# A two-block transformer pass on one core: copies ahead of exponents in the latent attention, and three other moves of weight work

**Profiler page.** One profiled execution on the slowest core, in us unless ns is written; L12 is line 12 of the kernel. 1 busy time (PEld: TensorE's weight loads), 2 busy tenths in 40 slices (PEclk: granted clock), 3 DMA queues, 4 the chain that ended last, 5 costly groups with the idle time before them and its releaser, 6 DMA issues.

```text
span 3912.4 us, 48733 instructions
## 1 busy us (share of the span) xinstructions
PE 3755.3 (96%) x19696; PEld 2926.7 (75%) x19696; DVE 2063.1 (53%) x3222; ACT 1441.0 (37%) x2373; POOL 87.0 (2%) x135
## 2 busy tenths in 40 slices
PE   7999999999998899999999999999999999999999
PEld 6787888888755557887767677688876666867887
DVE  4554555554633336556886544544478765345444
ACT  4333332222344333334344443422234445433222
POOL 0000000000000000001000000000010000000000
PEclk9999999999999999999999999999999999999999
DMA  6331533423110013333232032233232212323331
GB/s 211 104 98 47 160 109 100 135 81 119 50 46 22 17 57 100 97 97 102 86 95 76 28 113 93 75 105 97 88 109 79 87 54 83 107 70 95 96 97 57
DMA packets 395692, 346.16 MB, mean 88 GB/s; under 512 B 12048, under 2 KB 357648, under 8 KB 395344
## 3 DMA queue, kind: packets, MB, share of 16 engines
q1 hardware_dynamic: 388512, 321.71, 27.0%
q0 software_dynamic: 6960, 21.34, 2.0%
HBM read 330.96 MB, written 2.10 MB: 85 GB/s over the span
## 4 chain that ended last, share of the span: by engine, by line
PE 82%; DVE 10%; ACT 5%; issue 2%; DMA 1%; POOL 0%; ACTq 0%; DVEq 0%; POOLq 0%
PE ps L456 53%; PE ps L467 4%; PE ps L469 4%; PE ps L468 4%; DVE WL L418 2%; ACT WH L410 1%; PE ps L2532 1%; PE ps L2510 1%; PE ps L805 1%; PE ps L2119 1%; PE ps L2132 1%; DVE arena_m L2777 1%; PE ps L689 1%; PE ps L3215 1%; PE ps L3216 1%
## 5 line engine op out<-in xcount | busy, mean ns | idle before, releaser
L418 DVE TENSOR_TENSOR WL<-ring,WH 128x2048 fp32r<-128x2048 f32 (+4 forms) x245 | 498.1, 2033 | 356.9 <-ACT WH L410 356.4
L410 ACT CAST WH<-ring 128x2048 fp32r<-128x2048 f32 (+4 forms) x245 | 415.4, 1696 | 432.5 <-PE ps L456 319.1
L456 PE MATMUL ps<-MH,WH 128*128 128x512 f32 x976 | 381.6, 391 | 10.3 <-DVE WL L418 10.3
L456 PE MATMUL ps<-ML,WH 128*128 128x512 f32 x976 | 381.2, 391 | 0.0
L456 PE MATMUL ps<-MH,WL 128*128 128x512 f32 x976 | 380.9, 390 | 0.0
L456 PE MATMUL ps<-IH,WH 128*128 128x512 f32 (+1 forms) x892 | 330.5, 371 | 7.6 <-DVE modv L838 3.2
L456 PE MATMUL ps<-IL,WH 128*128 128x512 f32 (+1 forms) x892 | 327.1, 367 | 0.0
L456 PE MATMUL ps<-IH,WL 128*128 128x512 f32 (+1 forms) x892 | 326.3, 366 | 0.0
L467 PE MATMUL ps<-MH,WH 128*128 128x512 f32 x768 | 322.9, 420 | 0.0
L469 PE MATMUL ps<-MH,WL 128*128 128x512 f32 x768 | 302.7, 394 | 0.0
L468 PE MATMUL ps<-ML,WH 128*128 128x512 f32 x768 | 301.6, 393 | 0.0
(11 more groups left out here) (348 smaller groups left out, 6934.7 us busy)
## 6 DMA issues: line engine op xcount, KB each, us to landing
ring<-in_w_in SPq DMA_DIRECT2D x62, 1024.0 KB, 5.1
ring<-in_w_ada SPq DMA_DIRECT2D x48, 1024.0 KB, 8.0
ring<-in_ffn_w_up SPq DMA_DIRECT2D x88, 512.0 KB, 5.0
ring<-in_w_gu SPq DMA_DIRECT2D x88, 512.0 KB, 5.0
ring<-in_ffn_w_down SPq DMA_DIRECT2D x28, 768.0 KB, 4.8
ring<-in_w_down SPq DMA_DIRECT2D x28, 768.0 KB, 4.3
ring<-in_gla_w_in SPq DMA_DIRECT2D x24, 512.0 KB, 4.0
arena_m<-arena_m POOLq DMA_DIRECT2D x72, 128.0 KB, 2.8
```

The source lines that it names most:

```text
L410: nc.scalar.copy(split_slot(key, WH), raw_slot(key)).then_inc(act_done, mark("act", ("rounded", k)))
L418: nc.vector.tensor_tensor(split_slot(key, WL), raw_slot(key), split_slot(key, WH).bitcast(F32), ALU.subtract).then_inc(dve_done, mark("dve ...
L456: m = nc.tensor.matmul(out, l, r, start=(i == 0), stop=(i == len(pairs) - 1))
```

**Starting point.**

- median of 3 runs: 3913.64 us (3912.73 to 3917.03)
- profiled execution: 3914.16 us, its span 3912.4 us
- mean granted clock of PE: 0.991
- PE busy: 3755.3 us, 96% of the span
- PE weight loads: 2926.7 us, 75%
- DVE busy: 2063.1 us, 53%
- ACT busy: 1441.0 us, 37%
- POOL busy: 87.0 us, 2%
- chain that ended last: PE 82%, DVE 10%, ACT 5%, issue 2%, DMA 1%
- transfers: 346.16 MB, mean 88 GB/s

**Task.**

```python
def mla_qkv(h, w_down, ...):                     # latent attention, 8 heads
    c_q, c_kv, k_pe = jnp.split(h @ w_down, [...], axis=-1)
    kv = (rmsnorm(c_kv, kv_lora_norm) @ w_ukv).reshape(B, L, MLA_HEADS, MLA_NOPE + MLA_V)
    k_nope, v = kv[..., :MLA_NOPE], kv[..., MLA_NOPE:]
    k_nope = rmsnorm(k_nope, k_norm[:MLA_NOPE])
    k_pe = rmsnorm(k_pe, k_norm[MLA_NOPE:])[:, :, None, :]
    ...                                          # rope on k_pe and on the last 64 of q
    q = split_norm((rmsnorm(c_q, q_lora_norm) @ w_uq)..., q_norm)
def one(qblk):                                   # 128 queries against 768 keys
    s = jnp.einsum('bqhd,bkhd->bhqk', qblk, k).astype(jnp.float32) * scale
    p = jax.nn.softmax(s, axis=-1).astype(v.dtype)
    return jnp.einsum('bhqk,bkhv->bqhv', p, v)
def conv_ffn(h, w_up, conv_w, conv_b, w_down):   # first block
    u = depthwise_conv3(h @ w_up, conv_w, conv_b)
    a, g = jnp.split(u, 2, axis=-1)
    return (jax.nn.silu(g) * a) @ w_down
def swiglu(hn, w_gu, w_down):                    # second block
    g, u = jnp.split(hn @ w_gu, 2, axis=-1)
    return (jax.nn.silu(g) * u) @ w_down
```

**Change tried.** Four parts of the program are changed; what is computed stays as it is.

1. **Latent attention.** In each step ACT issued the first slot's fills, the exponents, the first copies, the second slot's fills, the second copies, the third slot. Now it issues for each of the first two slots the fills' copies (and of a mean only the Ln), the transposes' copies, then the squares and the Exp of the mean; after both the exponents; then the third slot. DVE has the V copies of the first slot ahead of the maximum and only the third slot behind the scaling. The first fills have their squares two groups ahead. The transposes of step 11's second head go to banks 6 and 7. The output pieces of steps 13 to 15 are spread over steps 13 to 16 and behind.
2. **Mixer norm.** The second weight piece is rounded and split behind all eight tiles.
3. **SwiGLU.** The third up piece is rounded before the Silu of tile 0, and its rest is taken before tile 0's product.
4. **Down group 0** is one piece of 1024 columns; in all four networks. On ACT and DVE the next up piece follows it directly.

```diff
@@ plan @@
+        def down_width(g):
+            return D if len(group(g)) == 1 else 512
+        def down_piece(tag, g, i):
+            return (("down", tag, g), 4 * i * P // down_width(g))
-                    pieces(("down", tag, g), rows, 0, D, True, 512)
+                    pieces(("down", tag, g), rows, 0, D, True, down_width(g))
@@ hnorm_act, hnorm_dve @@
-                        if spec[0][0] == "m" and i == 3:
-                            split_act(after(("idx", spec[0][1], 1)))
+            if spec[0][0] == "m":
+                split_act(after(("idx", spec[0][1], 1)))
...
@@ swiglu_act (swiglu_dve likewise) @@
                 if j == 0:
+                    split_act(after(("up", tag, 1)))
                     nc.scalar.wait_ge(dve_done, at(("gate_scaled", tag)))
...
                 else:
-                    split_act(after(("up", tag, j)))
+                    if j >= 2:
+                        split_act(after(("up", tag, j)))
@@ down_act @@
             split_act(after((("down", tag, g), 0)))
+            if down_width(g) == D:
+                return
@@ down_dve @@
-                if i == 0 or g < GROUPS - 1:
+                if i == 0 or (g < GROUPS - 1 and down_width(g) < D):
                     split_dve(after((("down", tag, g), i)))
@@ latent_first_units @@
-            for key, b in zip(normed, beside):
-                u += [("sq", key), b, ("mean", key)]
+            u += [("sq", key) for key in normed[:2]]
+            for i, key in enumerate(normed):
+                u += beside[i:i + 1]
+                u += [("sq", later) for later in normed[i + 2:i + 3]]
+                u.append(("mean", key))
...
-            return u + [("uv", 4), ("uv", 5), ("rot", 0)]
+            return u + [("uv", 3), ("uv", 4), ("uv", 5), ("rot", 0)]
@@ latent_slots @@
-            outs = {13: [[0], [1], [2]], 14: [[3], [4], [5]], 15: [[6], [7], []]}.get(s, [[], [], []])
+            outs = {13: [[0], [1], [2]], 14: [[3], [4], []], 15: [[], [5], []], 16: [[], [6], []]}.get(s, [[], [], []])
+        def turn_bank(i, e, c):
+            return 6 + c if (i, e) == (11, 1) else 4 + c
@@ latent_act @@
-                for unit in slots[0]:
-                    unit_act(g, unit)
+                for e in range(2):
+                    for unit in slots[e]:
+                        unit_act(g, unit)
+                    if s:
+                        mpt_act(s - 1, e)
+                    for unit in slots[e]:
+                        unit_late_act(unit)
                 if s < MLA_N:
                     mexp_act(s)
-                if s:
-                    mpt_act(s - 1, 0)
-                for unit in slots[1]:
-                    unit_act(g, unit)
-                if s:
-                    mpt_act(s - 1, 1)
                 for unit in slots[2]:
                     unit_act(g, unit)
+                    unit_late_act(unit)
@@ latent_dve @@
+                for unit in slots[0]:
+                    if unit[0] == "uv":
+                        unit_dve(g, unit)
                 if s < MLA_N:
                     mmax_dve(s)
                 for unit in slots[0]:
+                    if unit[0] != "uv":
+                        unit_dve(g, unit)
+                for unit in slots[1]:
                     unit_dve(g, unit)
                 if s < MLA_N:
                     mnorm_dve(s)
-                for unit in slots[1] + slots[2]:
+                for unit in slots[2]:
                     unit_dve(g, unit)
+            unit_dve(3, ("out", 7))
```

44 lines of the change are left out of this document (30 added, 14 removed).

**Outcome.** Faster: a run takes 0.65% less time than it did.

The changed kernel takes 3890.24 us (median of 4 runs, 3886.16 to 3894.27) where the kernel before takes 3913.58 on the same chip. The medians differ by 23.3 us; the ratio on record is 0.9935, with a 95% interval of 0.9922 to 0.9947 (20.7 to 30.5 us faster). The forecast was 3893.5, 20 us faster, with 3883 to 3905 as its range. The profiled execution took 3891.67 us, its span is 3889.8.

A forecast was written before the change was run, and what follows sets the result against it. The prediction took the matrix engine PE as the bound, its idle time as the gain: -7.1 - 12.9 - 4.3 - 2.6 + 0.3 = -26.6, +6.0 for clock, -20.6 from 3914.16; predicted 3893.5 us, range 3883 to 3905.

The forecast's parts named there:

- A1: First fills of the latent attention: with squares two groups ahead, eight waits and their lost overlap go, -7.1 us.
- Turn 3: Third of each four attention steps, three times: waits for copies behind exponents go, -2.5 us each with lost overlap.
- Turn 2: Attention steps 2, 6, 10: waits of 2.15 and 0.5 go, a new 3.1 us rotation wait comes; net +0.5 each.
- Turn 1: Attention turn before the rotation's, three times: short waits before the transposes of the weights go, -0.5 us each.
- A2: All attention steps after the first fills: copies before exponents, other banks in step 12, spread output pieces; -12.9 us.
- The mixers: Mixer norm, twice: second piece split behind the tiles starts its products 2.1 us earlier each, -4.3 in all; gap moves.
- The down groups: First down group in one piece, four networks: -0.3 in a0, 0 in a1, +0.3 each in b0 and b1; sum +0.3.
- The clock: Slow PE clock behind new stalls: 3.5 stretches of 1.7 us, two at mixers, one and a half at rotations; +6.0.
- Rival 1: No stall costs clock and the rotation waits only its short end: full -26.6, 3887.6 us; chance 0.22.
- Rival 2: Attention: exponents behind copies are late for the next scores in half of 16 steps, +10, 3904 us; chance 0.16.
- Rival 3: Gaps only change names: late exponents, mixer piece not earlier, down groups cost 2; -4.3, 3909.9 us; chance 0.10.
- Rival 4: Slower: scores wait behind exponents in all 16 attention steps, with slow clock; +11.3, 3925.5 us; chance 0.04.

The follow-up runs named there:

- experiment 4: Kernel after, with DVE's copies of V pieces made before the scalings that stood in their way: 3875.65 us, ratio to the kernel before 0.9908.
- experiment 8: Kernel after, with the transposes of step 11's second head in banks 4 and 5 again: 3879.13 us in one execution.
- part D alone: Kernel before, with only the first down group in one piece of 1024 columns: 3916.30 us, ratio 1.0010.
- experiment 1: Kernel before, with only the latent attention of the kernel after: 3890.22 us, ratio 0.9945.
- experiment 9: Kernel after, unchanged, profiled once more: 3883.38 us.
- experiment 10: Kernel before, unchanged, profiled once more: 3909.62 us.
- experiment 6: Kernel of experiment 4, with the next up piece's rest taken between the fourth and fifth residual addition: 3868.17 us, ratio to the kernel before 0.9882.
- experiment 7: Kernel of experiment 6, with the rotation of q ahead of the last two V pieces in the first fills: 3870.83 us, ratio to the kernel before 0.9886.

**Why the prediction was right, point by point.**

**The sum and its parts.** The total was right with some luck, as two errors offset each other. The attention was forecast at -7.1 - 12.9 = -20.0, or -17.4 with its share of the clock's charge (1.5 x 1.7), and brings -22.6 alone. The other parts were forecast at -6.6, or -3.2 with the mixers' 3.4, and the whole gains only 0.7 more than the attention alone: 5.2 us too little in one, 2.5 too much in the other. (The last line of the sum is also 0.5 off: 3913.64 - 20.6 is 3893.0.)

**The bound and the first fills.** PE's idle time was what could be gained, and A1 came as worked out: -7.8 against -7.1. No L481 (now L489) waits for a square. The 8 waits were 5.7 us of it and a shorter wait before the first scores 0.2, so that each also cost 0.24 of overlap, not 0.17.

**The steps.** Turn 3: -2.3 against -2.5 (step 3, 15.01 to 12.69). Turn 2: the rotation waits 2.66 us against 3.1 forecast, behind the very chain that was named, and step 2 is 0.6 longer at full clock against 0.5. This is the point of the prediction that experiment 4 shows outright. Turn 1, at -0.5 each, was too small: step 5 goes from 15.58 to 14.29 at full clock, step 9 the same, step 1 from 15.57 to 14.36. Step 0: scores(1) wait 0.72 for the exponents, against 0.7. Step 12: -5.35 against -5.4, of which the banks are 0.8 (experiment 8). Steps 13 to 16: -0.7 against -0.7. In sum, A2 was -12.9; where the slow clock is equal it is 8.2 + 5.35 + 0.7 = -14.2, and in the pair of profiles -11.1.

**The mixers** were mis-sized. The mechanism is right: no gap of 2.8 at L777, one of 2.57 at L467's place, the rest of the second piece done at 1830.52, 3.4 us after the last tile, where 3.5 was said. But the term "1851.30 today" was read in a stretch at the lower clock, where PE's matmuls start 0.43 us apart in place of 0.23. At full clock, in the trace of part D alone, the old order is at L467 1.1 us earlier and through the stage 1.5 earlier, so the move itself is 0.9 us in layer 0. The clock was charged again in a separate term (2 x 1.7 for the mixers), so that the sum was not far off: -4.3 + 3.4 = -0.9 in the prediction, -1.5 to -2.1 over the traces. The right way is a full-clock duration for both orders, and the slow stretch as a term with a chance for both.

**The third up pieces**: -1.46 and -1.45 against -1.3 each; done 2.2 us before PE wants it, as worked out (2.3).

**The down groups** were wrong: +0.3 forecast, +3.5 measured. The step that failed is "-0.3 in a0" and "+0.3 each for b0 and b1". In a0 a wait of 1.74 stands at 547.22 in the trace after, which I had not put there at all; in a1 the two waits of 3.1 and 1.8 became one of 5.2, as said, yet the stage is 0.8 longer in the trace of part D alone; in b0 and b1 the forecast's wait inside the group is there (2.09 against about 1.8), but I had priced it against the wait that it replaces and forgotten that it is long enough for a slow stretch to follow. My charge for the clock was made for the mixers and the rotation and left these out.

**The clock** was forecast at +6.0 (3.5 stretches of 1.7). Behind the twelve waits of the rotation in the four traces that have them (the kernel after twice, experiments 1 and 8) stand five slow stretches: 1.25 an execution, against 1.5. A stretch there costs 19.23 - 17.70 = 1.5 us. The number is near, but the sum needs the difference from the kernel before, and the rotation was charged as if that kernel had no such stretches. Behind its twelve waits of 2.15 stand four (the rows are under experiments 9 and 10). Behind the mixers' old waits stand seven in eight stages, against eight in sixteen with the new order. So of the +6.0 almost nothing is there as a difference, while the down groups of b0 and b1, five in ten stages against none in ten, had no charge. And "full speed" behind 2.15 was read from the transposes' 0.85, which is too early: in the second trace the slow clock comes behind them.

The Trainium skill's rule (TensorE: Matmul & The Clock Gate, What's actually happening), that recent activity releases the throttle, would have charged all three rotations; the traces show that a wait of 2.66 is followed by slow clock in some executions and not in others.

**The rivals.** Rival 1 (-26.6, no clock, a shorter wait at the rotation) was a little nearer in the number than the forecast: 3887.6 is 2.6 below the 3890.2 measured, 3893.5 is 3.3 above. Its conditions are not met: the rotation waits its 2.66, and a slow stretch stands behind five of twelve such waits. Rival 2 does not occur: only scores(1) wait for exponents. Of rival 3 the loss in the down groups is there, 2 said and 3.5 measured, and the mixers' gap that changes its name, though the stage is 0.9 shorter; its late exponents are not. Rival 4 has nothing for it.

**What to carry to other kernels.**

When a producer's work is moved behind another's in an in-order queue, list what then stands last in each queue: here the moves in the attention paid 22.6 us, and what they left, copies of 0.42 us behind a scaling that waits for the exponents, held 11 to 15 more. Put the short operations that free a bank ahead of the long ones that nobody waits for yet, on every engine. And read a duration from a stretch at full clock before taking a difference from it: a row in a slow stretch makes the wait ahead of it look 1.5 us dearer than its removal will bring.

**What the runs showed of the hardware.**

The lower level of PE's clock is not fixed by the program. In two profiles of one kernel nearly all waits over 0.3 us agree within 0.1 us (all but four of 121 in the kernel before), and the slow stretches stand at different places. Nor does the length of the wait alone decide. Counted over all traces that have the wait, a slow stretch followed

| wait, us | where | followed by a slow stretch |
|---|---|---|
| 1.32 | b0 and b1, experiments 6 and 7 | 0 of 4 |
| 1.54 to 1.58 | b0 and b1, two down pieces | 0 of 10 |
| 1.93 | before the first scores, experiment 7 | 1 of 1 |
| 2.09 | b0 and b1, one down piece, additions behind | 5 of 10 |
| 2.13 to 2.15 | steps 2, 6 and 10, old order | 4 of 12 |
| 2.15 to 2.34 | before the first scores | 9 of 11 |
| 2.57 to 2.58 | the mixer norms, new order | 8 of 16 |
| 2.65 to 2.66 | steps 2, 6 and 10, new order | 5 of 12 |
| 2.81 | the mixer norms, old order | 7 of 8 |
| 3.68 to 3.69 | step 12, old order | 4 of 4 |

Steps 3, 7 and 11 of the old order, with waits of 1.06 to 1.55, had one in three of twelve. So short waits are not safe everywhere, and about 2.15 us of waiting was followed by slow clock in a third of the cases at one place and in most at another; why the places differ is not shown. A stretch costs 1.5 to 1.7 us of a busy PE (18.77 against 17.13 in step 6 before, 17.83 against 16.21 in b0). It makes much of the spread between executions of one kernel, 3883 to 3894 us for the kernel after: its two profiled ones are 8.3 us apart, with 49.0 and 72.9 us at the lower level. And it is part of what experiment 6 gains: with waits of 1.32 in place of 2.09 no stretch followed in b0 and b1.
